# A DeltaNet encoder block on eight cores: the last value tiles in another order, and the first squares behind the weights' parts

## The chip, the cores and the metric

One Trainium2 chip, eight of its cores. Each core runs the same program on its own tokens; no data pass between the cores while they run. The time of a run is the device time of the slowest core, in microseconds (us). The kernel before took 306.13 us as the median of three runs (305.38 to 315.11).

## The reference, cut to what matters

One encoder layer on 512 tokens of width 1024. The part that the change touches is the beginning: a norm, a projection to keys and values, a short convolution and a chunked delta rule with four heads.

```
n     = rms_norm(h, g_mix)                       # needs the sum of squares over all 1024 features of a token
proj  = n @ w_in                                 # q, k, v, z, gates, ...
qkv   = silu(dwconv_centred(qkv, conv_qkv))      # three taps over positions
a     = where(strict, kb @ k.T * decay, 0)       # per chunk of 64 tokens
t_inv = triangular_solve(eye + a, eye)           # inverse of a unit triangular matrix per chunk
u, w  = t_inv @ vb, t_inv @ (kb * exp(g))
```

Behind it come the scan over the chunks, the output gate, a gated convolution beside it, a merge of the two, a squared-ReLU MLP of width 4096, a gated input embedding and a last norm.

## The kernel before, in words

Each core computes keys and values for all 512 tokens (as 8 chunks with a halo token on each side, 528 columns), the scan that leads to its own chunk, and then everything else for its own 64 tokens. The order of the work of all five queues is one list of steps, `SCHEDULE`, which `make_schedule` writes out by hand (line 186): TensorE (PE), VectorE (DVE), ScalarE (ACT) and GpSimd (POOL) each walk the same list and take from a step what is theirs, strictly in its order, with semaphores between the engines. SyncE (SP) only starts transfers: the weights come as a stream of slabs of 1 MB into 17 slots, and a slab is asked for when its slot comes free.

**The head.** The input x comes in four transfers of two pieces each (a piece is 128 features of all tokens), and the first weights in two halves. Keys and values are products of 32-bit numbers made from two parts, a rounded one and its rest: ACT makes `n_hi` of a piece (line 1117) and DVE the rest `n_lo` (line 1387); ACT makes `kv_hi` of a weight half (line 1130) and DVE `kv_lo` (line 1401). `two_parts j` does two pieces of x, `first_split i, h` the half h of the weights of tile i. Beside that the norm needs the sum of squares: `square j` squares two pieces on ACT (line 1123, two buffers take turns) and adds them up on DVE (line 1396). PE multiplies tiles 0 and 1 piece by piece (`kv i, k`, lines 743 to 745, three products each), and after piece 5 its step `sums` (lines 714 and 717, 32 matmuls of one column) waits for the last add. `roots` and `norm` (line 725) follow, with pieces 6 and 7 of the two tiles between the two on PE.

**The last value tiles.** There are eight tiles: 0 to 3 keys, 4 to 7 values. When PE has finished a tile, DVE scales it (`kv_norm`, line 1428); in `kv_conv` ACT takes the middle tap (line 1150), DVE adds the outer two (lines 1433 and 1434) and ACT applies SiLU (line 1152); in `tokens` PE transposes the tile in four blocks (line 774) into one PSUM bank, and DVE scales that into `v_tok` (line 1442). All value tiles use the same PSUM bank, so the transposes of tile 7 wait for the `v_tok` of tile 6.

Among these steps stands the inverse, which grows in levels and is done for two groups g of chunks: `grow g, l` and `join g, l` are 16 or 20 small matmuls on PE (line 811). After a `grow`, DVE copies the result (line 1584); after a `join`, ACT copies it (line 1192), DVE transposes it (line 1570) and ACT widens it (line 1202). `level l` is one large product with a mask on DVE (line 609). PE, which would wait for these, does pieces of the own-token projections between them: `unit j, k` (line 1020), two matmuls of 512 columns each on weights of the stream, and `halo j, r` (line 1036). `halo_make` prepares on POOL what `halo` needs. These pieces, and the last steps of the value tiles, wait in the list `dense`; `fill(n)` takes steps from its front until n units are done.

In the profile each of these matmuls of 32-bit numbers counts twice: a `grow` of 16 is x32 there, a `join` of 20 is x40, and a `unit` is x4.

## Time and profile before

| what | value |
|---|---|
| median of three runs | 306.13 us (305.38 to 315.11) |
| the profiled execution | 304.13 us |
| its span on the slowest core, core 5 | 302.4 us |
| spans of the other cores | 290.5 to 302.1 us |
| PE busy on core 5 | 276.9 us (92%) |
| DVE, ACT busy on core 5 | 123.3 us (41%), 101.4 us (34%) |
| weights and inputs read | 73.77 MB |
| PE's share of the chain of work that ended last | 73% |

A span runs from the first to the last instruction of a core. The profile shows the slowest core; the rows of other cores come from the same execution. "Granted clock" is the share of TensorE's full clock that was granted. Matmuls overlap, and their ends are modelled, so that the start of the next one tells more than a duration.

### The profile page before, as it was taken

The page shows a single profiled execution, that of the slowest core. Times are in us where ns is not written, and L with a number is a line of the kernel's source. Part 1 is how long each engine was busy: PE and PEld are TensorE (multiplying, and loading weights), DVE is VectorE, ACT ScalarE, POOL GpSimd, SP SyncE. Part 2 cuts the span into 40 slices and gives each one's busy share as a digit, 9 for nine tenths or more (in the row PEclk, how much of TensorE's full clock was granted, in tenths as well). Part 3 has the DMA queues.
Part 4 walks back from the last instruction along what each step waited for, and adds up shares of the span by engine and source line. Part 5 has one row for each costly group of instructions (what it writes and reads, how often), then busy time and mean ns, then how long its engine had stood idle before and what let it go on. Part 6 is the DMA issues. An engine that isn't in the chain of part 4 may idle for free.

```text
span 302.4 us, 5792 instructions; the slowest of 8 cores (290.5 to 302.4 us)
## 1 busy us (share of the span) xinstructions
PE 276.9 (92%) x2480; PEld 166.9 (55%) x2480; DVE 123.3 (41%) x275; ACT 101.4 (34%) x226; POOL 8.7 (3%) x19
## 2 busy tenths in 40 slices
PE   0689999999997999999999999999999999999772
PEld 0689899799984555656564666443333323333221
DVE  0885759499876345251326532322010000000224
ACT  3862659945343152823313114100111100000142
POOL 0000004000000000000500000000000000000000
PEclk9997999999999999999999999988888888888885
DMA  7999877040419998469979999999999999999301
GB/s 209 271 328 334 299 204 216 0 141 2 141 25 283 319 324 308 150 176 272 306 264 282 327 276 296 284 302 335 324 336 338 346 340 328 345 353 308 115 2 36
DMA packets 11834, 74.41 MB, mean 246 GB/s; under 512 B 1312, under 2 KB 1952, under 8 KB 3488
## 3 DMA queue, kind: packets, MB, share of 16 engines
q1 hardware_dynamic: 11808, 74.03, 77.0%
q8 instruction: 20, 0.33, 0.4%
q14 instruction: 6, 0.05, 0.0%
HBM read 73.77 MB, written 0.26 MB: 245 GB/s over the span
## 4 chain that ended last, share of the span: by engine, by line
PE 73%; DVE 10%; ACT 8%; DMA 3%; issue 3%; SPq 1%; DVEq 0%; ACTq 0%
PE dense L1020 42%; PE extra L811 6%; DMA ring_a<-stream 3%; PE dense L743 3%; PE extra L870 3%; PE extra L916 2%; PE dense L744 2%; PE dense L1061 2%; PE dense L745 2%; PE dense L1036 2%; PE extra L843 2%; PE extra L906 1%; DVE sq_x L1396 1%; DVE conv_t L1433 1%; DVE conv_t L1434 1%
## 5 line engine op out<-in xcount | busy, mean ns | idle before, releaser
L743 PE MATMUL dense<-n_hi,kv_hi 128*128 128x264 f32 x128 | 40.1, 313 | 11.2 <-DVE kv_lo L1401 10.4
L1020 PE MATMUL dense<-ring_a,k_t 128*64 128x512 f32 x80 | 42.9, 692 | 0.6 <-issue 0.6
L1020 PE MATMUL dense<-ring_b,k_t 128*64 128x512 f32 x88 | 39.3, 701 | 1.0 <-issue 1.0
L744 PE MATMUL dense<-n_lo,kv_hi 128*128 128x264 f32 x128 | 37.6, 294 | 0.0
L745 PE MATMUL dense<-n_hi,kv_lo 128*128 128x264 f32 x128 | 37.5, 293 | 0.0
L743 PEld LDWEIGHTS dense<-n_hi,kv_hi 128*128 128x128 f32 x128 | 25.5, 199 | 12.2 <-DVE kv_lo L1401 10.4
L811 PEld LDWEIGHTS extra<-ring_c 64*64 64x64 f32 x648 | 22.4, 135 | 10.7 <-issue 9.8
L1020 PE MATMUL dense<-ring_a,k_tok 128*64 128x512 f32 x48 | 25.8, 700 | 0.0
L744 PEld LDWEIGHTS dense<-n_lo,kv_hi 128*128 128x128 f32 x128 | 25.5, 199 | 0.2 <-issue 0.2
L745 PEld LDWEIGHTS dense<-n_hi,kv_lo 128*128 128x128 f32 x128 | 25.3, 198 | 0.0
L1020 PE MATMUL dense<-ring_a,n_own 128*64 128x512 f32 x80 | 25.2, 614 | 0.0
L811 PE MATMUL extra<-ring_c 64*64 64x32 f32 x648 | 24.4, 220 | 0.0
L1020 PE MATMUL dense<-ring_c,k_t 128*64 128x512 f32 x40 | 21.4, 681 | 0.6 <-issue 0.6
L1020 PE MATMUL dense<-ring_b,n_own 128*64 128x512 f32 x64 | 20.9, 614 | 0.3 <-ACT conv_t L1297 0.3
L1020 PEld LDWEIGHTS dense<-ring_b,k_t 128*64 128x64 f32 x88 | 11.1, 156 | 15.8 <-issue 15.8
L1297 ACT ACTIVATE conv_t<-dense 128x512 f32<-128x512 f32 x7 | 4.1, 594 | 44.4 <-PE dense L1020 42.1
L1746 DVE TENSOR_TENSOR h_t<-h_t,dense 128x256 f32<-128x256 f32 x4 | 1.7, 417 | 42.0 <-PE dense L1061 42.0
L1020 PEld LDWEIGHTS dense<-ring_a,k_t 128*64 128x64 f32 x80 | 11.6, 154 | 12.5 <-issue 12.5
L1020 PE MATMUL dense<-ring_b,k_tok 128*64 128x512 f32 x48 | 17.7, 700 | 0.0
L1020 PE MATMUL dense<-ring_c,k_tok 128*64 128x512 f32 x32 | 17.3, 699 | 0.0
L1202 ACT ACTIVATE ring_c<-ring_c,masks 128x320 f32<-128x320 f32 x20 | 10.0, 554 | 11.7 <-DVE ring_c L1564 7.0
L1020 PEld LDWEIGHTS dense<-ring_c,k_tok 128*64 128x64 f32 x32 | 5.0, 157 | 11.5 <-issue 11.5
(293 smaller groups left out, 405.5 us busy)
## 6 DMA issues: line engine op xcount, KB each, us to landing
ring_a<-stream SPq DMA_DIRECT2D x28, 1024.0 KB, 13.2
ring_b<-stream SPq DMA_DIRECT2D x27, 1024.0 KB, 12.1
ring_c<-stream SPq DMA_DIRECT2D x10, 1024.0 KB, 12.1
xn<-x_in SPq DMA_DIRECT2D x4, 528.0 KB, 10.0
ring_a<-stream SPq DMA_DIRECT2D x2, 512.0 KB, 8.3
ring_a<-stream SPq DMA_DIRECT2D x4, 256.0 KB, 25.0
masks<-masks_in SPq DMA_DIRECT2D x1, 800.0 KB, 16.3
h_t<-x_own SPq DMA_DIRECT2D x1, 256.0 KB, 16.2
```

What stands on the lines that cost most here:

```text
L743: mm(o, kv_hi[:, i % 2, w], n_hi[:, k, t], start=first_k, stop=False)
L744: mm(o, kv_hi[:, i % 2, w], n_lo[:, k, t], start=False, stop=False)
L745: last = mm(o, kv_lo[:, i % 2, w], n_hi[:, k, t], start=False, stop=last_k)
L811: last = mm(compact_bank(at)[half(e), i, :], lhs(half(e), i), rhs(half(e), i), start=True, stop=True)
L843: last = mm(o(h), lhs(h), rhs(h), start=start, stop=stop)
L870: last = mm(at_head(at, half(e))(h), lhs[half(e), b * H + h, :], rhs[half(e), b, h, :], start=True, stop=True)
L916: last = mm(step_bank(n, h), step_map[n][:, h, :], states[(n - 1) % 2][:, h, :], start=False, stop=h % 2 == 1)
L1020: last = mm(dense[half(e), j % 2, :], x, weights(*at), start=k == 0, stop=last_unit)
L1036: last = mm(dense[n * HALO_M:(n + 1) * HALO_M, j % 2, :], halo_t[:, k, :], slab(s)[:, at * PW:(at + 1) * PW], start=r == 0, stop=last_r)
L1061: last = nc.tensor.transpose(turned(j)[:, i * P:(i + 1) * P], src, ident)
L1202: last = A(of_group(tri_x, g)[:, :, quarter(h)], of_group(xt_c, g), ACT.Copy, scale=in_half[h])
L1297: A(tokens_of(j), src, ACT.Copy).then_inc(evac_s, 1)
```

## The change: two orders in the list of steps

No instruction is added or taken away, and no tile, buffer or wait is written anew; only the places of steps in `make_schedule` change. In the head the two `first_split` steps of a weight half come ahead of `square 0`, and from then on the squares of a pair of pieces come behind the parts of the next pair. Among the last value tiles, `tokens 6`, `kv_conv 7` and `halo_make` are put, in this order, directly behind `unit 0, 0`, and `fill` takes such steps along at once, so that they come ahead of `join 0, 2`; `tokens 7` then falls behind `unit 0, 2` and `join 1, 2`.

```
-    s = [("two_parts", 0), ("square", 0), ("first_split", 0, 0), ("first_split", 1, 0), ("two_parts", 1),
-         ("first_split", 0, 1), ("first_split", 1, 1), ("square", 1), ("two_parts", 2), ("square", 2),
-         ("two_parts", 3), ("square", 3)]
+    s = [("two_parts", 0), ("first_split", 0, 0), ("first_split", 1, 0), ("square", 0), ("two_parts", 1),
+         ("first_split", 0, 1), ("first_split", 1, 1), ("two_parts", 2), ("square", 1), ("two_parts", 3),
+         ("square", 2), ("square", 3)]
...
-    steps.insert(1, ("tokens", KV_TILES - 2))
-    steps.insert(3, ("tokens", KV_TILES - 1))
+    ahead = [("tokens", KV_TILES - 2), ("kv_conv", KV_TILES - 1), ("halo_make",)]
+    steps[1:1] = ahead
+    steps.insert(3 + len(ahead), ("tokens", KV_TILES - 1))
...
-              *last[4:6], ("tokens", H + 1), last[6], ("kv_conv", H + 2), last[7], ("kv_norm", H + 3), ("kv_conv", H + 3),
-              ("halo_make",), *steps]
+              *last[4:6], ("tokens", H + 1), last[6], ("kv_conv", H + 2), last[7], ("kv_norm", H + 3), *steps]
...
-        while dense and dense[0][0] == "evac":
+        while dense and (dense[0][0] == "evac" or dense[0] in ahead):
```

The order on PE at the last value tiles (line 811 with x20 is `join 0, 2`, with x16 `grow 1, 2` and then `join 1, 2`; line 774 is `tokens 6` and `tokens 7`; line 1020 are the units from `unit 0, 0` on):

```order
 L811 MATMUL extra<-ring_c 64x32 x16
 L1020 MATMUL dense<-ring_a,n_own 64x512 x2
-L811 MATMUL extra<-ring_c 64x32 x20
 L774 MATMUL extra<-masks,conv_t 128x128 x4
-L1020 MATMUL dense<-ring_a,n_own 64x512 x2
+L811 MATMUL extra<-ring_c 64x32 x20
+L1020 MATMUL dense<-ring_a,n_own 64x512 x4
+L811 MATMUL extra<-ring_c 64x32 x16
 L774 MATMUL extra<-masks,conv_t 128x128 x4
-L1020 MATMUL dense<-ring_a,n_own 64x512 x2
-L811 MATMUL extra<-ring_c 64x32 x16
```

The transposes of tile 6 moved ahead of `join 0, 2`; between them and the transposes of tile 7 there now stand two joins and two units, where one unit stood.

The order on DVE at the same place (line 1428 is `kv_norm 7`, 1433 and 1434 the outer taps of tile 7, 1570 the transposes behind `join 0, 2` and `join 1, 2`, 609 is `level 3`):

```order
 L1428 TENSOR_TENSOR sq_x<-dense,rs 128x528
-L1433 SCALAR_TENSOR_TENSOR conv_t<-sq_x,cols,conv_t 128x512
-L1434 SCALAR_TENSOR_TENSOR conv_t<-sq_x,cols,conv_t 128x512
-L1570 STREAM_TRANSPOSE ring_c<-ring_c 128x320
-L1442 TENSOR_TENSOR v_tok<-extra,k_cols 128x4x128 x2
-L609 TENSOR_TENSOR ring_c<-ring_c,masks 128x1280
-L1570 STREAM_TRANSPOSE ring_c<-ring_c 128x320
+L1442 TENSOR_TENSOR v_tok<-extra,k_cols 128x4x128
+L1433 SCALAR_TENSOR_TENSOR conv_t<-sq_x,cols,conv_t 128x512
+L1434 SCALAR_TENSOR_TENSOR conv_t<-sq_x,cols,conv_t 128x512
+L1570 STREAM_TRANSPOSE ring_c<-ring_c 128x320
+L609 TENSOR_TENSOR ring_c<-ring_c,masks 128x1280
```

`v_tok` of tile 6 moved from behind the first transpose of line 1570 to ahead of the taps of tile 7; that of tile 7 now comes behind both transposes and behind the mask product.

The order on DVE in the head (from the first rests of x to the first step of `roots`, line 1409):

```order
 L1387 SCALAR_TENSOR_TENSOR n_lo<-xn,cols,n_hi 128x528 x2
+L1401 TENSOR_TENSOR kv_lo<-ring_a,kv_hi 128x512 x2
 L1396 TENSOR_TENSOR sq_x<-sq_x 128x528
+L1387 SCALAR_TENSOR_TENSOR n_lo<-xn,cols,n_hi 128x528 x2
 L1401 TENSOR_TENSOR kv_lo<-ring_a,kv_hi 128x512 x2
 L1387 SCALAR_TENSOR_TENSOR n_lo<-xn,cols,n_hi 128x528 x2
-L1401 TENSOR_TENSOR kv_lo<-ring_a,kv_hi 128x512 x2
 L1396 TENSOR_TENSOR sq_x<-sq_x 128x528 x2
 L1387 SCALAR_TENSOR_TENSOR n_lo<-xn,cols,n_hi 128x528 x2
-L1396 TENSOR_TENSOR sq_x<-sq_x 128x528 x2
-L1387 SCALAR_TENSOR_TENSOR n_lo<-xn,cols,n_hi 128x528 x2
-L1396 TENSOR_TENSOR sq_x<-sq_x 128x528 x2
+L1396 TENSOR_TENSOR sq_x<-sq_x 128x528 x4
```

The adds of a pair moved behind the rests of the next pair, so that four of the seven adds stand together at the end; ACT's squares (line 1123) moved in the same way behind `n_hi` (line 1117) and `kv_hi` (line 1130). The orders of POOL and SP did not change.

## Rows read from the trace of the kernel before

**Rows 1.** The page, part 2, core 5: granted clock and DMA in 40 slices, tenths.
```profile
PEclk9997999999999999999999999988888888888885
DMA  7999877040419998469979999999999999999301
```
**Rows 2.** Spans of all cores and their mean granted clock.
```profile
core 4: 302.1 us, clock 0.929
core 5: 302.4 us, clock 0.923
core 6: 293.5 us, clock 0.993
```
**Rows 3.** Who waited for whom, PE of core 0: total us, times, longest.
```profile
PE dense L1020 <- DMA ring_b<-stream: 2.2, 1, 2.2
```
**Rows 4.** Timeline, core 5, last value tiles: start us, us, instruction [idle before it].
```profile
90.15 0.63 ACT L1152 ACTIVATE conv_t<-conv_t 128x512 f32<-128x512 f32 x1 [1.61 <-DVE conv_t L1434]
90.88 1.35 PE L811 MATMUL extra<-ring_c 64*64 64x32 f32 x40
91.92 0.75 DVE L1433 SCALAR_TENSOR_TENSOR conv_t<-sq_x,cols,conv_t 128x512 f32<-128x512 f32 x1 [0.79 <-ACT conv_t L1150]
92.17 0.66 PE L774 MATMUL extra<-masks,conv_t 128*128 128x128 f32 x4
92.75 1.08 PE L1020 MATMUL dense<-ring_a,n_own 128*64 128x512 f32 x4
93.49 0.63 ACT L1152 ACTIVATE conv_t<-conv_t 128x512 f32<-128x512 f32 x1 [1.60 <-DVE conv_t L1434]
94.02 0.42 ACT L1192 ACTIVATE ring_c<-extra 128x320 f32<-128x320 f32 x1
94.47 0.51 DVE L1570 STREAM_TRANSPOSE ring_c<-ring_c 128x320 f32<-128x320 f32 x1 [1.02 <-ACT ring_c L1192]
94.91 0.65 DVE L1442 TENSOR_TENSOR v_tok<-extra,k_cols 128x512 f32<-128x512 f32 x1
95.71 0.63 PE L774 MATMUL extra<-masks,conv_t 128*128 128x128 f32 x4 [1.87 <-DVE v_tok L1442]
96.98 1.48 DVE L609 TENSOR_TENSOR ring_c<-ring_c,masks 128x1280 f32<-128x1280 f32 x1
```
**Rows 5.** Busy time by stretch, core 5; the last three: granted clock, DMA share, GB/s.
```profile
240.00:250.00 10.00, 10.00 (x42) 3.46 (x40) 0.69 (x1) 1.28 (x2) 0.00 (x0) 0.81 1.01 346
```
**Rows 6.** Timeline, core 5, the head.
```profile
8.91 1.13 ACT L1130 ACTIVATE kv_hi<-ring_a 128x512 fp32r<-128x512 f32 x2
12.87 1.15 ACT L1130 ACTIVATE kv_hi<-ring_a 128x512 fp32r<-128x512 f32 x2 [1.25 <-DMA ring_a<-stream]
20.32 1.52 DVE L1396 TENSOR_TENSOR sq_x<-sq_x 128x528 f32<-128x528 f32 x2
21.99 1.09 PE L714 MATMUL extra<-ones,sq_x 128*66 128x1 f32 x16 [1.31 <-DVE sq_x L1396]
23.57 0.59 PE L743 MATMUL dense<-n_hi,kv_hi 128*128 128x264 f32 x1
28.09 1.05 PE L725 MATMUL extra<-rs,ones 66*128 66x264 f32 x4
```
**Rows 7.** Timeline, core 2, the same place.
```profile
21.73 1.09 PE L714 MATMUL extra<-ones,sq_x 128*66 128x1 f32 x16 [0.45 <-DVE sq_x L1396]
23.32 0.39 PE L743 MATMUL dense<-n_hi,kv_hi 128*128 128x264 f32 x1
26.36 1.05 PE L725 MATMUL extra<-rs,ones 66*128 66x264 f32 x4
```
**Rows 8.** Timeline, core 4, the same place.
```profile
11.00 1.15 ACT L1130 ACTIVATE kv_hi<-ring_a 128x512 fp32r<-128x512 f32 x2 [1.09 <-DMA ring_a<-stream]
23.18 1.06 PE L714 MATMUL extra<-ones,sq_x 128*66 128x1 f32 x16
```
**Rows 9.** Timeline, core 6, ACT, the third pair of pieces.
```profile
16.32 1.36 ACT L1117 ACTIVATE n_hi<-xn,cols 128x528 fp32r<-128x528 f32 x2 [1.21 <-DMA xn<-x_in]
```

## The prediction

> **What bounds the kernel now.** I read the spans first: cores 4 and 5 set the end, some 9 us behind core 6 [rows 2]. Then the page's slices: PE's granted clock is 9 or more in tenths up to slice 28 of 40 (some 210 us), but for a 7 in the fourth (23 to 30 us), and 0.8 from there on, while the DMA share falls to 4 to 6 tenths in slices 17 and 18, at 121 to 136 us [rows 1]; so the stream of weights is not the limit in the middle. The busy times by stretch show the tail on core 5: PE is busy without a gap (10.00 of 10.00 us) at a granted clock of 0.81, with the DMA at its full share as well [rows 5]. In the list of waits, PE of core 5 waits for no slab at all; core 0, at full clock, does, once for 2.2 us [rows 3]. So on the core that sets the end PE's own order of work is the path from its first matmul to the last, and a wait that leaves PE leaves the end too. PE's two waits that the change aims at are both in the timeline: 1.87 us ahead of the transposes of tile 7 [rows 4], and 1.31 us ahead of the sums of squares [rows 6].
>
> **The value tiles.** Before, the chain of the 1.87 us is this [rows 4]: SiLU of tile 7 (93.49, 0.63 long) stands on ACT ahead of the copy behind `join 0, 2` (94.02); DVE's transpose waits for that copy (94.47); `v_tok` of tile 6 stands behind the transpose (94.91 to 95.56); and the transposes of tile 7 wait for `v_tok`, since both tiles use one PSUM bank (95.71). The SiLU of tile 7 has nothing to do with tile 6; it is in the way only by ACT's order.
>
> Now the same place in the new order, each step by its row:
> - Transposes of tile 6: PE is free for them at 90.88, where the join started. They need the SiLU of tile 6, which ends at 90.15 + 0.63 = 90.78. From the end of `v_tok` (95.56) to PE's start (95.71) a handover took 0.15 us, so they start at about 90.93: 0.05 us lost. The slack here is nothing, so every later end of that SiLU would cost PE its full amount.
> - `v_tok` of tile 6 then runs at about 91.6 to 92.3, ahead of the first outer tap, which began at 91.92. The taps and the SiLU of tile 7 move back by 0.3 to 0.4 us, to an end at 94.5. The copy and the transpose behind `join 0, 2` move back as much, to an end of about 95.3.
> - The mask product of `level 3` (1.48 us) no longer stands behind two `v_tok`: it runs at about 95.2 to 96.7 instead of 96.98 to 98.46.
> - PE meanwhile has 0.58 us of transposes (92.17 to 92.75), the join at 1.29 (90.88 to 92.17), two units of 1.0 each and the smaller join at 1.3 at most: 90.93 + 0.58 + 1.29 + 2.0 + 1.3 = 96.1. The transposes of tile 7 then need the SiLU of tile 7 (94.5 + 0.15) and `v_tok` of tile 6 (92.3): 1.4 us of slack. One unit on, at 97.7, `grow 0, 3` needs the mask product (96.7 + 0.15): 0.85 us of slack.
>
> The wait goes and no other takes its place: 1.87 - 0.05 = 1.8 us, on every core alike, since the code and the durations are alike. `halo_make` runs on POOL, which waits for the last product of tile 7 and for nothing that moves; SP's transfers are asked for when PE lets go of a slab, so they follow PE. In the tail the same 1.8 us of work may fall on the other side of the fall to 0.81; then it is worth up to 1.8 / 0.81 = 2.2 us. I take 1.8, as the fall may as well follow the work.
>
> **The head.** On ACT two squares (1.1 us) leave the place ahead of `kv_hi`, on DVE one add (1.52 / 2 = 0.76 us) leaves the place ahead of `kv_lo`. Where the weights have landed by then, the first matmul comes up to 0.8 us earlier; core 5's first `kv_hi` waited for nothing at 8.91, so it gets between 0 and 0.8 [rows 6]. Core 4's waited 1.09 us for its half [rows 8] and gets nothing.
>
> But the early start isn't on the path. PE had finished its first six pieces and waited 1.31 us for the last add when the sums began at 21.99 [rows 6]. From the second weight half on (12.87) both ACT and DVE do the same twelve operations each in another order, and DVE ends with adds as before; the last ones now take turns with ACT's two buffers, a handover or two of about 0.05 us. So the sums of core 5 come 0 to 0.1 us later, and its early start turns into a longer wait: 1.3 + 0.8 = 2.1 us at most. On core 4 the squares and the add of the first pair ran in the hole that the weights left; they leave it and join the row ahead of the sums, at a price between 0 and 0.76 us (one add), where the sums followed PE's own work without idling (23.18) [rows 8]; I take the middle, 0.4. PE then goes on in a fixed order (24 matmuls of pieces 6 and 7, norm), so a later sum is a later everything.
>
> **The sum.** Core 5: 302.4 + 0.1 - 1.8 = 300.7; core 4: 302.1 + 0.4 - 1.8 = 300.7 us. The profiled execution took 304.13, its span 302.4; the change of the slowest span is -1.7. The median of the runs shown is 306.13, 2.0 above the profiled execution; **306.1 - 1.7 = 304.4 us**.
>
> **The rivals.**
> - *The clock falls behind the sums on a core that kept it so far.* Core 5, whose fourth slice shows the 7 [rows 1], waited 1.31 us ahead of the sums, and its 24 matmuls behind them took 28.09 - 23.57 = 4.52 us [rows 6]; core 2 waited 0.45 us, and the same took 26.36 - 23.32 = 3.04 us [rows 7]. PE before a sum gets idler by up to 0.8, so core 2's wait becomes up to 1.25. The price is 1.48 us. Against it: core 5, which sets the end, has paid already, and core 4 had no wait there. If it strikes a core that sets the end, 1.48 of the 1.7 is gone: 305.9. The Trainium skill ("TensorE: Matmul & The Clock Gate", Part 1, What's actually happening) speaks for this rival and against the change: the lower clock is the default, and only activity lifts it. By that rule more waiting ahead of 32 matmuls of one column is a risk on each core; the two cores above agree with it.
> - *The squares get stuck behind a late piece of x* (the other side). Core 6 waited 1.21 us for the third pair of pieces, until 16.32 [rows 9]. Before, the squares of the second pair ran in that hole; now they stand behind the late pair, in ACT's row and DVE's. It decides as soon as that pair lands later than DVE is done with the rests of the second weight half: from there on the pair of adds (1.52 us, [rows 6]) is no longer hidden and the sums come 1.5 later. PE, with a wait like core 2's, then waits 0.45 + 1.5 = 1.95 us, more than core 5 did, and the clock falls too: 1.5 + 1.5 - 1.8 = +1.2, 307.3 us, slower. Against it: of the four cores with rows here one shows it, and it isn't one that sets the end; x lands at another time in each execution.
> - *The stream swallows it.* If all cores kept their clock, PE would wait for slabs at the end, as core 0 does, and a gain in the middle only counts if SP asks for slabs earlier. The DMA share of 4 to 6 tenths at 121 to 136 us says that it does, as transfers then wait for PE and not the other way round. If not: 306.1.
> - *No slack at the transposes of tile 6*: a SiLU later by x costs x. On core 5 it's 0.05; half the gain would need 0.9, more than a whole SiLU, for which nothing in the trace speaks. It stays inside the range.
>
> **How the numbers follow.** Forecast, both steps as written: 0.6, 304.4, with its own range from 302.8 (2.2 in place of 1.8, and 1.2 for the spread of the runs, of which two lie 0.75 apart) to 305.2. The clock falls on the slowest: 0.15, 305.9. Late x and clock: 0.13, 307.3. The stream swallows it: 0.07, 306.1. Something else: 0.05. The range takes in all of these but the last: 302.0 to 307.5. About 2% (6.1 us) is what a measurement of this kernel can tell from no change; none of these cases reaches it, so within 2% gets 0.92, and the rest is for runs at another granted clock in the tail: faster 0.05, slower 0.03.
>
> **What would show it.** Right: PE's list of waits has no `v_tok` row at line 774; `tokens 6` directly behind the first unit; the first `halo` about 1.8 us earlier against the end of the last value product; the sums at 22 to 23.6 us as before, with a longer wait for the add on cores whose weights came early. Wrong: a wait at line 774 for the SiLU, or at line 811 for the mask product or the widened copy, of over 0.3 us; sums earlier by more than 0.3 us; or a core 4 or 5 whose PE waits for slabs.

## The result, and the profile after

The changed kernel took **296.19 us** (median of four executions, 295.89 to 301.81); the kernel before, beside it, 306.96 us (305.38 to 315.11). The ratio is 0.9684 with a 95% interval of 0.9646 to 0.9721: faster by 2.8 to 3.5%. The forecast was 304.4, in a range of 302.0 to 307.5; the time lies 6 us below the range's lower end. Ratios here compare undisturbed executions alone, and an execution with one late core of the eight mostly counts as disturbed; so in the experiments the medians of all executions, and the spans of single cores, stand beside them.

Spans and mean granted clocks of the changed kernel's cores, of the profiled execution (295.92 us), three of eight lines:
```profile
core 0: 292.4 us, clock 0.982
...
core 5: 294.1 us, clock 0.971
...
core 7: 293.8 us, clock 0.972
```
No core stands out as cores 4 and 5 did at 302 us [rows 2]. The page, part 2, of its slowest core, core 5 (granted clock and DMA in 40 slices, tenths):
```profile
PEclk9996899999999999999999999999999999998895
DMA  7999909203131999772995969879999999999911
```
The row of 8s of the kernel before, which starts at slice 27 (some 197 us) [rows 1], is gone, and that is most of the difference between these two profiled executions. Before, cores 4 and 5 ran their last 100 us at 0.81 and ended at least 8.6 us behind the other six, which ended at 290.5 to 293.5 us; the eight cores of the changed kernel ended at 289.7 to 294.1. Nothing here shows that the change took the 8s away: none of the 17 other profiles, of old orders or new, has 0.81 over the last 100 us, and a late pair comes to the changed kernel too: in its execution of 301.81 us cores 0 and 1 ended at 299.8 and 300.0 us, at mean clocks of 0.929 and 0.924, as cores 4 and 5 did before (0.929 and 0.923 [rows 2]). The fourth slice is lower than before, 6 for 7. That is the head, and it is the price of half of the change.

**The value tiles**, timeline of core 5 (start us, us, instruction, [idle before it]), which answers to [rows 4]:
```profile
93.77 0.63 ACT L1152 ACTIVATE conv_t<-conv_t 128x512 f32<-128x512 f32 x1 [1.61 <-DVE conv_t L1434]
94.51 0.66 PE L774 MATMUL extra<-masks,conv_t 128*128 128x128 f32 x4
95.20 0.69 DVE L1442 TENSOR_TENSOR v_tok<-extra,k_cols 128x512 f32<-128x512 f32 x1 [0.45 <-PE extra L774]
96.38 1.94 PE L1020 MATMUL dense<-ring_a,n_own 128*64 128x512 f32 x8
97.37 0.63 ACT L1152 ACTIVATE conv_t<-conv_t 128x512 f32<-128x512 f32 x1 [1.86 <-DVE conv_t L1434]
98.80 1.45 DVE L609 TENSOR_TENSOR ring_c<-ring_c,masks 128x1280 f32<-128x1280 f32 x1
99.53 0.66 PE L774 MATMUL extra<-masks,conv_t 128*128 128x128 f32 x4
```
The transposes of tile 7 start at 99.53 without idle time: their SiLU ended at 98.00, their `v_tok` at 95.89. The wait of 1.87 us is gone and none has taken its place. From `unit 0, 0` to the start of `grow 0, 3` the same work took 9.70 us before (89.87 to 99.57) and takes 7.63 now (93.50 to 101.13), 2.1 us less; 1.8 was forecast.

**The head**, timeline of core 5 of the kernel before (one line, where DVE makes the rests of the second weight half; the rest is [rows 6]), then of core 5 and of core 3 of the changed kernel:
```profile
13.53 1.29 DVE L1401 TENSOR_TENSOR kv_lo<-ring_a,kv_hi 128x512 fp32r<-128x512 f32 x2 [1.06 <-ACT kv_hi L1130]
```
```profile
14.69 1.29 DVE L1401 TENSOR_TENSOR kv_lo<-ring_a,kv_hi 128x512 fp32r<-128x512 f32 x2 [1.42 <-ACT kv_hi L1130]
15.87 1.36 ACT L1117 ACTIVATE n_hi<-xn,cols 128x528 fp32r<-128x528 f32 x2 [0.69 <-DMA xn<-x_in]
20.80 3.14 DVE L1396 TENSOR_TENSOR sq_x<-sq_x 128x528 f32<-128x528 f32 x4
24.08 1.57 PE L714 MATMUL extra<-ones,sq_x 128*66 128x1 f32 x16 [2.86 <-DVE sq_x L1396]
31.70 1.05 PE L725 MATMUL extra<-rs,ones 66*128 66x264 f32 x4
```
```profile
15.61 1.29 DVE L1401 TENSOR_TENSOR kv_lo<-ring_a,kv_hi 128x512 fp32r<-128x512 f32 x2
20.96 3.14 DVE L1396 TENSOR_TENSOR sq_x<-sq_x 128x528 f32<-128x528 f32 x4
24.24 1.09 PE L714 MATMUL extra<-ones,sq_x 128*66 128x1 f32 x16 [0.31 <-DVE sq_x L1396]
28.87 1.05 PE L725 MATMUL extra<-rs,ones 66*128 66x264 f32 x4
```
DVE now ends with four adds in a row (3.14 us) instead of two (1.52). PE waits for the last one 2.86 us on core 5; on the eight cores the wait is between nothing and 3.0 us. The longer row by itself is not what PE waits for, since the adds left other places: from the rests of the second weight half to the end of the last add DVE took 8.31 us before (13.53 to 21.84 on core 5) and takes 8.49 on core 3 (15.61 to 24.10). On core 5 it takes 9.25 (14.69 to 23.94), as ACT waited 0.69 us for the third pair of pieces of x; on cores 0 and 7, with such waits of 1.31 and 1.79 us, it takes 9.86 and 10.36. Both cores shown begin the sums at about the same time, but from there to the norm core 5 takes 7.6 us and core 3 takes 4.6. The stretches of core 5 name the reason; the last three columns are granted clock, DMA share and GB/s:
```profile
20.00:24.00 4.00, 1.22 (x11) 1.01 (x9) 3.62 (x6) 1.91 (x4) 0.56 (x1) 1.00 1.01 322
24.00:28.00 4.00, 3.92 (x38) 3.92 (x39) 0.87 (x6) 0.31 (x2) 0.00 (x0) 0.56 1.03 350
28.00:32.00 4.00, 4.00 (x22) 3.96 (x21) 2.53 (x7) 1.06 (x1) 0.00 (x0) 0.58 0.97 332
```
The clock falls behind the idle time to about half. So the head lost, and yet the median fell by 10.8 us (306.96 to 296.19) where the value tiles had been priced at 1.8. The experiments look for the rest.

### The profile page after: what moved, and what is told of

Its sections match the earlier page's. It is cut to its first block, busy times and chain, and to the rows that moved or that the text cites. A ratio compares the mean times of both kernels' runs of the same rounds, so it can differ in the third digit from the quotient of the medians.

```text
span 294.1 us, 5792 instructions; the slowest of 8 cores (289.7 to 294.1 us)
## 1 busy us (share of the span) xinstructions
PE 265.7 (90%) x2480; PEld 166.0 (56%) x2480; DVE 123.3 (42%) x275; ACT 101.5 (35%) x226; POOL 9.0 (3%) x19
## 4 chain that ended last, share of the span: by engine, by line
PE 66%; DMA 14%; DVE 8%; ACT 7%; issue 3%; SPq 1%; DVEq 0%; ACTq 0%
PE dense L1020 31%; DMA ring_b<-stream 10%; PE extra L811 7%; DMA xn<-x_in 4%; PE dense L743 3%; PE extra L870 3%; PE dense L744 3%; PE dense L745 3%; PE extra L916 2%; PE dense L1036 2%; PE extra L843 2%; PE dense L1061 2%; PE extra L906 1%; DVE sq_x L1396 1%; ACT junk L1164 1%
## 5 line engine op out<-in xcount | busy, mean ns | idle before, releaser
L1020 PE MATMUL dense<-ring_a,k_t 128*64 128x512 f32 x80 | 35.9, 596 | 0.6 <-issue 0.6
L1020 PE MATMUL dense<-ring_b,k_t 128*64 128x512 f32 x88 | 32.3, 594 | 1.0 <-issue 1.0
L1020 PE MATMUL dense<-ring_a,k_tok 128*64 128x512 f32 x48 | 21.4, 594 | 1.3 <-DMA ring_a<-stream 1.3
L1020 PE MATMUL dense<-ring_c,k_t 128*64 128x512 f32 x40 | 18.3, 596 | 0.6 <-issue 0.6
L1020 PEld LDWEIGHTS dense<-ring_b,k_t 128*64 128x64 f32 x88 | 9.8, 137 | 12.6 <-issue 12.6
L1020 PEld LDWEIGHTS dense<-ring_a,k_t 128*64 128x64 f32 x80 | 10.3, 137 | 10.0 <-issue 10.0
L1020 PE MATMUL dense<-ring_c,k_tok 128*64 128x512 f32 x32 | 14.4, 594 | 0.0
L1020 PEld LDWEIGHTS dense<-ring_b,k_tok 128*64 128x64 f32 x48 | 4.9, 152 | 12.8 <-issue 9.7
```

What stands on the lines that cost most here:

```text
L1020: last = mm(dense[half(e), j % 2, :], x, weights(*at), start=k == 0, stop=last_unit)
```

## The experiments

They ran in four groups, each on one chip beside the kernel before. Since the time of an execution is that of its slowest core, one late core of eight decides it; the table therefore counts cores over all executions of a kernel. The lower quartile is the span that a quarter of these cores stay under: it tells of the quiet cores, those that kept their clock, and the last two columns tell of the late ones. Left out are three times the four cores of a die, where all four lay above 299 us (two in group 1's kernel before, one in `e6_wait`); in group 4 cores 4 to 7 alone are counted, as the others ran at a lower clock in nearly every execution of every kernel. No profile shows where the executions that were left out lost their time.

| group, kernel | median of all (range), executions | lower quartile of the cores' spans | cores above 297, up to 303.5 us | cores above 303.5 us |
|---|---|---|---|---|
| 1, before | 307.50 (301.68–326.43), 18 | 292.8 | 33 of 136 | 10 |
| 1, `e1_tiles` | 297.54 (293.39–300.93), 6 | 289.5 | 5 of 48 | 0 |
| 1, `e2_head` | 305.96 (297.91–316.50), 7 | 293.6 | 8 of 56 | 6 |
| 1, `e3_after` | 299.29 (296.10–302.30), 6 | 291.3 | 4 of 48 | 0 |
| 1, `e4_tiles_fill` | 301.83 (300.82–302.71), 14 | 291.5 | 52 of 112 | 0 |
| 2, before | 307.71 (299.01–314.02), 9 | 292.5 | 12 of 72 | 8 |
| 2, `e5_dense` | 303.14 (297.89–304.22), 5 | 293.8 | 5 of 40 | 0 |
| 2, `e6_wait` | 302.33 (298.74–334.14), 5 | 294.9 | 11 of 36 | 0 |
| 2, `e7_tiles_beside` | 301.39 (295.88–305.01), 5 | 291.6 | 4 of 40 | 0 |
| 2, `e8_after_beside` | 298.71 (297.61–303.67), 5 | 293.9 | 2 of 40 | 0 |
| 3, before | 307.70 (298.86–314.90), 15 | 294.2 | 39 of 120 | 11 |
| 3, `e9_tiles` | 298.17 (297.38–301.25), 5 | 292.2 | 3 of 40 | 0 |
| 3, `e10_after` | 300.84 (298.36–303.42), 12 | 292.8 | 28 of 96 | 0 |
| 3, `e11_early` | 297.88 (296.45–298.38), 5 | 290.2 | 0 of 40 | 0 |
| 3, `e12_clump` | **295.23** (294.79–296.06), 5 | 289.5 | 0 of 40 | 0 |
| 4, before | 309.42 (305.42–322.29), 9 | 292.2 | 2 of 36 | 1 |
| 4, `e13_before` | 310.25 (306.24–316.96), 3 | 291.5 | 0 of 12 | 1 |
| 4, `e14_clump_old` | 303.75 (300.52–318.28), 7 | 290.7 | 2 of 28 | 0 |
| 4, `e15_clump_after` | 299.87 (293.91–303.11), 7 | 289.0 | 0 of 28 | 0 |
| 4, `e16_clump` | 297.12 (296.34–301.70), 7 | 287.5 | 0 of 28 | 0 |

Of the 460 counted cores of kernels with the old value tiles and their wait, 37 ended above 303.5 us; of the 636 of kernels with the new tiles, or with the wait filled (`e6_wait`, which has the new tiles and a wait put back, among them), none did.

### The two halves of the change apart

`e1_tiles` has the second and third piece of the change's diff alone (value tiles), `e2_head` the first alone (head), `e3_after` all of it. `e4_tiles_fill` is `e1_tiles` with two steps of piece 6 ahead of the sums:
```
-    s += [("sums",), ("roots",), ("kv", 0, KD - 2), ("kv", 0, KD - 1), ("split", 2), ("kv", 1, KD - 2), ("kv", 1, KD - 1),
+    s += [("kv", 0, KD - 2), ("kv", 1, KD - 2), ("sums",), ("roots",), ("kv", 0, KD - 1), ("split", 2), ("kv", 1, KD - 1),
```


> Only the new order of the last value tiles; the head as before. Theory A (the fall of the granted clock to 0.81 in the tail comes and goes with the execution, not with the order; the change itself is worth under 1%): before and this kernel both show executions in which all cores keep their clock, the fastest of before at 294 to 297 us, and this kernel 1.0 to 1.9 us faster than those. Theory B (the new order of the value tiles keeps two cores out of 0.81): before stays at 304 to 308, this kernel at 294 to 297, ratio 0.965 to 0.975. Theory C (the new head does that): this kernel stays with before at 302 to 306.

> Only the new head; the value tiles as before. Theory A: no faster than before in executions where all cores keep their clock; the sums come 0 to 1.5 us later and on cores that waited over 1 us ahead of them the clock falls, so 0 to 3 us slower. Theory B: with before at 304 to 308, or slower. Theory C: this kernel at 294 to 298 while before stays at 304 to 308.

> The changed kernel again, beside its two halves. Theory A: 294 to 297 us in undisturbed executions, and within 1% of before's undisturbed ones. Theories B and C: ratio 0.965 to 0.972 again, before without one execution under 300.

> The new order of the value tiles, the head as before, and piece 6 of tiles 0 and 1 ahead of the sums on PE. If PE's wait ahead of the sums and the lower clock behind it cost what the trace says (0.2 to 1.3 us of wait, 1.5 us of lower clock on a core that waits over 1 us), this one is 0 to 1.5 us faster than the value tiles alone, and PE's wait for the last add is under 0.3 us; if the sums come later by the 1.5 us of the piece and the chain behind them sets the norm, it is up to 0.7 us slower than the value tiles alone.

Measured: the value tiles alone gave a ratio of 0.971 (0.9642 to 0.9778), the whole change 0.9847 (0.9753 to 0.9941), the tiles with the fill 0.9976 (0.9933 to 1.002); the head alone gave no ratio and stayed at a median of 306 us, beside 307.5 for the kernel before. That the value tiles are the whole gain, and that the new head gives part of it back, is the likelier reading; the intervals of the first two ratios overlap, but the two later pairs (`e10_after` against `e9_tiles`, `e15_clump_after` against `e16_clump`) point the same way, by 2.7 and 2.8 us of the medians. The ratio of `e3_after` lies outside what was expected, 0.965 to 0.972, and `e1_tiles` came out at theory B's ratio, though its profile speaks against theory B's mechanism, as cores 4 to 7 ran at 0.81 there between some 210 and 250 us, with a break. That the fill lost 4 us against `e1_tiles` was not foreseen. In its profile PE waited ahead of the sums on no core, and yet six of the eight cores (1 and 3 to 7) ran at half clock from between 27 and 32 us to between 47 and 51 us.

The profile of `e2_head`, which has the old value tiles, showed what the gain may be made of. Timeline and stretches of its core 0, which ended at 304.6 us while core 3 ended at 294.6:
```profile
96.39 1.08 PE L1020 MATMUL dense<-ring_a,n_own 128*64 128x512 f32 x4
99.35 0.72 PE L774 MATMUL extra<-masks,conv_t 128*128 128x128 f32 x4 [1.88 <-DVE v_tok L1442]
100.00 1.98 PE L1020 MATMUL dense<-ring_a,n_own 128*64 128x512 f32 x4
```
```profile
100.00:105.00 5.00, 5.00 (x39) 2.80 (x40) 2.33 (x3) 0.44 (x1) 0.00 (x0) 0.50 0.97 300
...
115.00:120.00 5.00, 5.00 (x48) 2.74 (x46) 1.92 (x3) 0.71 (x2) 0.00 (x0) 0.50 0.48 177
120.00:125.00 5.00, 5.00 (x46) 2.27 (x42) 0.30 (x1) 1.18 (x3) 0.00 (x0) 0.64 0.31 102
```
A unit takes 1.08 us ahead of the wait and 1.98 behind it, and the granted clock stays at half (1.2 of 2.4 GHz) for over 20 us. **The wait at the tile-7 transposes doesn't only cost 1.9 us; on some cores it also costs the clock.**

### The fall in the kernel before itself

`e13_before` is the kernel before, unchanged, profiled once more.

> The kernel before, unchanged, for one more profile. Theory A (a clock fall behind the idle time ahead of the tile-7 transposes sets the end of most executions): 300 to 313 us, and the core with the longest span shows 0.50 for 5 to 25 us from about 97 us on, or for 15 us and more in the head, while the others show 1.00 there. Theory B (the tail at 0.81 sets the end, as in the first profile): the longest core shows 1.00 from 96 to 130 us and 0.8 behind 200 us.

Measured: 306.24 us, core 0 last at 304.4. Timelines of core 0 and of core 2 of the same die (span 295.6), with the first matmuls of the own query (line 843), some 45 us on:
```profile
97.62 0.63 PE L774 MATMUL extra<-masks,conv_t 128*128 128x128 f32 x4 [1.87 <-DVE v_tok L1442]
98.17 1.89 PE L1020 MATMUL dense<-ring_a,n_own 128*64 128x512 f32 x4
100.00 2.35 PE L811 MATMUL extra<-ring_c 64*64 64x32 f32 x32
...
144.70 0.68 PE L843 MATMUL extra<-q_t,k_t 128*64 128x64 f32 x8
```
```profile
99.09 0.63 PE L774 MATMUL extra<-masks,conv_t 128*128 128x128 f32 x4 [1.87 <-DVE v_tok L1442]
99.65 1.08 PE L1020 MATMUL dense<-ring_a,n_own 128*64 128x512 f32 x4
100.66 1.35 PE L811 MATMUL extra<-ring_c 64*64 64x32 f32 x32
...
136.82 0.68 PE L843 MATMUL extra<-q_t,k_t 128*64 128x64 f32 x8
```
Both cores wait 1.87 us for the same thing. Core 0 then runs at half clock (its row 100.00:105.00 shows 0.50, core 2's 1.00), core 2 doesn't. Core 0 was 1.47 us ahead (97.62 to 99.09) and is 7.88 behind at the query: the fall cost it 9.35 us, five times the wait. Theory A held. Over the four profiles with the old value tiles, 7 of 32 cores fell there, for 3 to 24 us (three in `e2_head`, four in `e13_before`, none in the first profile of before and none in `e14_clump_old`); in the 13 profiles of kernels that have the new tiles or a filled wait, and no wait put back, 0 of 104. Of the eight cores that ended above 297 us in those four profiles, five had fallen there, among them the only two above 303.5. What decides whether a core falls isn't known. The first profile of before, on which the prediction rests, was one in which none of the eight cores fell.

### Filling the wait, and putting it back

`e5_dense` leaves the kernel before as it is, but for products into a free bank ahead of the old tile-7 transposes; `e6_wait` is `e1_tiles` with a wait there.
```
             def tokens(i):
+                if i == KV_TILES - 1:                                    # e5_dense
+                    for at in 2 * unit_matmuls(0, 1):
+                        mm(dense[0:C, 1, :], n_own[:, at[1], 1:1 + C], weights(*at), start=True, stop=True)
+                if i == KV_TILES - 1:                                    # e6_wait
+                    pe.wait_ge(tri_s[1], 3)
                 pe.wait_ge(silu_s, i + 1)
```


> The kernel before with its old orders, and eight extra 512-column products into a free bank (2.0 us at full clock, two passes of a unit's four of 1.0 us) put on TensorE where it stood idle for 1.88 us ahead of the tile-7 transposes. They compute nothing that is used; the output is unchanged. Theory A (the idle time ahead of the tile-7 transposes lowers TensorE's clock on single cores for up to 22 us, and these cores set the end): the transposes come at most 0.3 us later than before, no core shows 0.50 between 96 and 125 us, the executions above 302 us vanish and the median falls from about 307 to 294 to 300. Theory B (what counts is the wait's own length, or the place of the value tiles in the order): nothing on the path has become shorter, so 302 to 308 as before, with cores of 298 to 310 us.

> The new order of the value tiles with the old head (the kernel that ran at 293.4 to 300.9 us), plus one wait on TensorE ahead of the tile-7 transposes, for ScalarE's widened inverse of group 1 that it made idle for about 2.4 us by the trace. Nothing else is changed. Theory A (idle time there lowers the clock): cores show 0.50 for several us behind the wait and spans of 298 to 310 us come back; median 301 to 309, at least 5 us above the kernel without the wait. Theory B (the wait costs its own length): plus 0 to 2.4 us, median 295 to 300, and the clock between 96 and 125 us stays at 1.00 on every core.

Measured, `e5_dense`: the products took longer than expected, timeline of core 2:
```profile
93.82 1.08 PE L1023 MATMUL dense<-ring_a,n_own 128*64 128x512 f32 x4
94.73 3.60 PE L766 MATMUL dense<-ring_a,n_own 128*64 128x512 f32 x8
98.25 0.66 PE L777 MATMUL extra<-masks,conv_t 128*128 128x128 f32 x4
```
So the transposes came 4.43 us behind the unit's start instead of 2.96 on core 5 of the kernel before [rows 4]: 1.5 us of path were *added*, as the lower quartile shows (293.8 against 292.5). Even so the median fell by 4.6 us, though the ranges of five and nine executions overlap; in its profile no core fell at this place, and none of 40 ended above 303.5 us, against 8 of 72. Here a longer path with a busy TensorE did no worse than a shorter one with a wait, and its late cores were less late. The forecast of 294 to 300 missed all the same: cores still ended at 299 to 302.4. The profile shows why for one of them; core 1 lost its clock in the *head*, from 32 us on.

Measured, `e6_wait`, core 5:
```profile
98.39 0.66 PE L776 MATMUL extra<-masks,conv_t 128*128 128x128 f32 x4 [2.29 <-ACT ring_c L1204]
98.97 1.47 PE L1022 MATMUL dense<-ring_a,n_own 128*64 128x512 f32 x4
100.37 2.35 PE L813 MATMUL extra<-ring_c 64*64 64x32 f32 x40
```
```profile
100.00:104.00 4.00, 4.00 (x50) 2.41 (x48) 0.49 (x1) 0.00 (x0) 0.00 (x0) 0.50 1.01 328
```
The wait of 2.3 us brought the fall back on 7 of the 8 cores, for 3 to 7 us, right behind it; the clock part of theory A holds. The median of 302.33 us lies in theory A's range too, but `e1_tiles` was not run on this chip. Beside `e7_tiles_beside`, which has no such wait and was, the lower quartile is 3.3 us higher (294.9 against 291.6) and the median 0.9. The late cores did not come back: no counted core of 36 came above 303.5 us, as the falls were short. Why the clock comes back after 3 to 7 us here and after up to 24 us in the old order isn't settled.

### The head: filling its wait

`e7_tiles_beside` is `e1_tiles` with the following in `sums`, `e8_after_beside` the changed kernel with the same and 16 in place of 8. What the products make is never read.
```
+                def beside(n):
+                    for _ in range(n):
+                        mm(extra[:, 3, 0:XC // 2], kv_hi[:, 1, 0:P], n_hi[:, 0, 0:XC // 2], start=True, stop=True)
+                beside(8)
                 pe.wait_ge(ones_s, 1)
...
                     mm(extra[0:CW, 1, c:c + 1], sq_x[:, 0, c * CW:(c + 1) * CW], ones[:, 0:1], start=True, stop=True)
+                    beside(c % 4 == 3)
```


> The new order of the value tiles with the old head, plus sixteen extra 264-column products of the head's own operands into a free bank: eight ahead of the sums of squares and one after every fourth of the sums' 32 one-column products. They add 16 x 0.12 = 1.9 us at full clock, and nothing uses them. Theory A (what is left of the spread up to 300.9 us comes from the clock falling behind the sums' idle time and one-column products): no core at 0.50 between 26 and 54 us, executions 293 to 297, none at 300; it would be the best version. Theory B (the sums do not set the clock, their length does): the later sums cost 0 to 1.9 us and the executions at 300 stay, median 297 to 300. Theory C (extra work in the head is swallowed by the slab stream, and the 300s come from the end of the program): same as without it, 293 to 301.

> The changed kernel with extra 264-column products of the head's own operands into a free bank, 16 ahead of the sums of squares (1.9 us at full clock, about its wait of 0.2 to 2.9 us) and 8 between the sums' one-column products (1.0 us). Nothing uses them. Theory A (the new head's longer wait for the squares lowers the clock on some cores for up to 26 us): with the wait filled no core stays at 0.50 between 26 and 52 us, and the executions at 299 to 302 vanish: 293 to 297. Theory B (the later sums cost their own length only): 1 to 3 us more than the changed kernel, 297 to 302.

Measured: 301.39 and 298.71 us, with cores at up to 303.2 and 301.9. In the profiled executions no core ran at half clock for more than some 4 us; in others some cores ended late, and where they lost it wasn't recorded. So the fill did not mend the head, and theory A's numbers missed. That nothing but the idle time ahead of the sums lowers the clock falls with it: in the profile of `e7_tiles_beside` PE waited ahead of the sums on no core, and three (1, 3 and 4) still fell for some 3 us behind them. The late core of `e3_after`, core 4 (span 297.9), shows another part of the cause; line 756 holds the 16-column products of the input with the gate weights:
```profile
22.53 1.25 PE L714 MATMUL extra<-ones,sq_x 128*66 128x1 f32 x16 [2.20 <-DVE sq_x L1396]
29.02 1.25 PE L725 MATMUL extra<-rs,ones 66*128 66x264 f32 x4
30.21 1.25 PE L756 MATMUL extra<-cols,xn 128*64 128x16 f32 x32
33.39 1.04 PE L756 MATMUL extra<-cols,xn 128*64 128x16 f32 x16
...
46.36 1.04 PE L756 MATMUL extra<-cols,xn 128*64 128x16 f32 x16
```
```profile
34.00:38.00 4.00, 4.00 (x36) 3.69 (x34) 2.66 (x9) 2.37 (x4) 0.00 (x0) 0.50 0.57 213
...
46.00:50.00 4.00, 4.00 (x30) 3.73 (x30) 0.61 (x3) 0.46 (x2) 0.00 (x0) 0.50 0.10 16
50.00:54.00 4.00, 4.00 (x26) 4.00 (x26) 2.73 (x6) 2.55 (x4) 0.00 (x0) 0.71 0.95 387
```
PE is busy 4.00 of 4.00 us and stays at 0.50 as long as such light products stand between the dense ones, one group to each step of key tile 2; some 5 us after the last of them, at about 52 us, the clock is back. The late core 1 of `e5_dense`, with the old head, shows the same from 32 to 52 us. In the 13 profiles of kernels with this mixture, 11 of 104 cores stood at 0.50 at 36 us, six of them in `e4_tiles_fill`, and came back between 47 and 53 us. The next runs move these products.

### Moving the light products of the head

`e9_tiles` and `e10_after` repeat `e1_tiles` and the changed kernel. `e11_early` and `e12_clump` are `e1_tiles` with the same light products elsewhere. `e12_clump`:
```
+    s += [("small", 0), ("small", 1)]
     for k in range(0, KD - 2, 2):
...
-          ("norm",), ("kv_norm", 0), ("small", 0), ("small", 1), ("kv_norm", 1), ("kv_conv", 0), ("kv_conv", 1), ("own_norm",)]
+          ("norm",), ("kv_norm", 0), *(("small", k) for k in range(2, KD)), ("kv_norm", 1), ("kv_conv", 0), ("kv_conv", 1), ("own_norm",)]
-    beside = {2: {k: [("small", k + 2)] for k in range(KD - 2)},
+    beside = {2: {},
```
`e11_early` has the first line too, `small 2` and `small 3` behind the norm, and `small k + 4` beside step k of key tile 2, for k below 4.

> The new order of the value tiles with the old head once more, on a chip beside the changed kernel and two new heads. Theory A (the value tiles are the whole gain; the new head only trades one cause of late cores for another): at or below the changed kernel, 293 to 301, no core above 303.5 us. Theory B (the new head brings part of the gain): 1 to 3 us above the changed kernel.

> The changed kernel once more. Theory A (the new head's longer wait for the squares costs something on some cores): 296 to 302, not below the new value tiles alone. Theory B (the new head helps): below them by 1 to 3 us.

> The new order of the value tiles, the old head, and the eight light products of the input with the 16 gate columns (16 matmuls of 16 columns per depth) moved two places earlier: depths 0 and 1 ahead of the first projection, where TensorE stands idle for the first kv_lo until 10 to 12 us, 2 and 3 behind the norm, 4 to 7 beside the first four steps of key tile 2; its last four steps run with no light work between them. Same work in all. Theory A (light work between the dense steps keeps a fallen clock down until 47 to 52 us; and it costs path): 1.1 us off TensorE's path, a fallen core recovers by about 42 us instead of 52, so the executions at 298 to 303 lose 3 to 5 us: 291 to 298. Theory B (the slab stream sets the end of undisturbed cores): lowest times as without it, 293. Theory C (the early light products delay the first projection, or change nothing in the clock): 294 to 302.

> As the kernel with two light products early, but depths 2 to 7 all stand in one row behind the norm, and key tile 2 runs eight dense steps with nothing between. Theory A (dense work lifts the clock, light work does not): cores may fall to 0.50 in the row of light products, but each is back at 1.00 within 5 us of key tile 2's start, by 42 us; no core above 297 us; executions 292 to 298 with little spread. Theory B (a long row of light products takes the clock of every core, and the recovery costs more than the mixture did): lowest 296, median 298 to 302.

Measured: `e12_clump` is the best kernel, 294.79 to 296.06 us, at a ratio of 0.9733 (0.9681 to 0.9784); the changed kernel beside it took 298.36 to 303.42 (1.0011, 0.9915 to 1.0107: by its ratio no faster than the kernel before, whose median of all executions is 6.9 us higher), the value tiles alone 297.38 to 301.25 (0.9854, 0.9758 to 0.9951), `e11_early` 296.45 to 298.38 (0.9832, 0.9755 to 0.991). On core 6 of `e12_clump` the head's clock does fall, and one sees it come back:
```profile
29.96 4.21 PE L757 MATMUL extra<-cols,xn 128*64 128x16 f32 x96
34.10 0.59 PE L744 MATMUL dense<-n_hi,kv_hi 128*128 128x264 f32 x1
...
38.80 0.29 PE L744 MATMUL dense<-n_hi,kv_hi 128*128 128x264 f32 x1
```
```profile
34.00:38.00 4.00, 4.00 (x21) 3.96 (x20) 2.91 (x10) 2.40 (x4) 0.00 (x0) 0.50 0.62 236
38.00:42.00 4.00, 4.00 (x32) 4.00 (x32) 1.93 (x5) 2.06 (x5) 0.00 (x0) 0.92 0.69 236
```
All 96 entries of the light products take 4.21 us in one row, and from 34.10 dense work runs without a break: 0.22 us from one matmul to the next at half clock, 0.12 from 38.80 on. The core has its clock back 4.6 us after the light work ends, some 13 us sooner than core 4 of `e3_after`, and ended at 293.0. In the four profiles with this row (`e12_clump` and the three runs of the next section) five of 32 cores fell there, and all were back between 36 and 41 us. Part of the gain over `e9_tiles` isn't the clock: `e11_early` and `e12_clump` both put the first two groups of light products where PE stood idle, and the lower quartile falls from 292.2 to 290.2 and 289.5. What the row itself brings is read from `e12_clump` against `e11_early`: 295.23 against 297.88 us, with ranges that don't overlap. In `e11_early` the mixture is two steps shorter; its late core, core 4 (295.5), came back between 46 and 48 us instead of by 42, and its times reach 0.4 us over theory A's. For `e12_clump` theory A held in each number.

### The two places once more, with the better head

`e14_clump_old` is the kernel before, `e15_clump_after` the changed kernel, each with the three lines of `e12_clump`; `e16_clump` repeats `e12_clump`.

> The old order of the value tiles with the old head's squares and weights, but with the light products in the places that gave 294.8 to 296.1 us beside the new value tiles (depths 0 and 1 ahead of the first projection, 2 to 7 in a row behind the norm). Theory A (two separate places lose the clock, and this mends only the head's): cores of 303 to 312 us remain, executions 299 to 312, median 302 to 309; the new value tiles are then worth 7 to 13 us at this head. Theory B (the head was the main cause of the late cores): 295 to 299.

> The changed kernel (new value tiles, new order of squares and weights) with the light products in the same places, so that it differs from the 294.8 to 296.1 us kernel by the new order of squares and weights alone. Theory A (with dense work right behind them, a later sum of squares costs its own wait and a short recovery, no more): 295 to 299, 0 to 2.5 us above the kernel with the old squares. Theory B (the new order loses the clock for long whatever follows): executions at 299 to 303 as in the changed kernel.

> The best kernel so far once more (new value tiles, old squares and weights, light products moved), beside the one with the new squares. It should give 293 to 297 again with no core above 297 us; if it shows executions of 299 and more, the earlier five were luck.

Measured: with the old value tiles 303.75 us, with the new ones 297.12, with the new squares too 299.87. On cores 4 to 7 the highest spans were 302.1, 292.9 and 292.0, the lower quartiles 290.7, 287.5 and 289.0. So at a head in which the clock recovers, the new value tiles are still worth 6.6 us by the medians, a little under what theory A gave, and 3.2 by the quartiles; in the profile of `e14_clump_old` no core fell at the wait, so that this run doesn't show the fall itself. The new squares and weights cost 1.5 by the quartiles and 2.8 by the medians. `e16_clump` itself didn't keep its forecast: it ran to 301.7, with cores of 298.0 to 299.9 among the four that ran at a lower clock.

## Why the prediction was wrong, by its own steps

- **The order of the value tiles: each step came out nearly as written.** Tile 6's transposes start at 94.51 right behind the SiLU's end at 94.40; tile 7's have 1.5 us of slack, 1.4 with the handover of 0.15 us that the forecast counted (forecast 1.4); the mask product ends at 100.25, and `grow 0, 3` stands behind the unit that runs from 100.12 to 101.13: 0.9 us, 0.7 with the handover (forecast 0.85).
- **The term of 1.8 us for that wait is the step that failed.** The prediction says "the wait goes and no other takes its place: 1.87 - 0.05 = 1.8 us, on every core alike". On a quiet core that holds in kind: the lower quartiles fall by 3.3 us (292.8 to 289.5) and 2.0 (294.2 to 292.2). But behind the same wait, 7 of 32 cores lost half their clock (core 0 of `e13_before` lost 9.35 us by it), and with eight cores in a run the late one sets the time in most executions. The term for the clock behind this wait was put at nothing, and it was the larger one: medians with the new value tiles are 9.5 to 10.0 us lower. That the 10.8 us of the result itself come from such falls is carried over from these runs: the executions of the kernel before that stood beside it left no profile, and the one profile that the prediction had shows no fall at this place. The prediction weighed the clock's fall behind the sums alone. The rule that it cites there (the Trainium skill, "TensorE: Matmul & The Clock Gate", Part 1, What's actually happening: the lower clock is the default, activity lifts it) bears on any wait; `e13_before`, with 1.08 and 1.89 us for the same unit behind the same wait, agrees on core 0; core 2, with the same wait, kept 1.08.
- **"So on the core that sets the end PE's own order of work is the path" rested on one execution.** It took 304.13 us, its late cores ran at 0.81 in the tail [rows 2, 5], and none of its cores had fallen in the middle. The 302.4 us from which the sum starts were thus the span of a core with such a tail, which none of the 17 other profiles shows over the last 100 us. (The 0.8 starts at slice 27 and not behind 28; nothing in the sum hangs on it.) The three runs of before lay between 305.38 and 315.11, all above the profiled one: most of that spread came from something the profile did not show, and the prediction put 1.2 us of it into a range. That was the hint.
- **The head: the sign was right, the size too small.** Forecast +0.1 on core 5 and +0.4 on core 4, with a wait of 2.1 us at most; measured were waits of up to 3.0 us, and on quiet cores +1.8 (`e3_after` against `e1_tiles`), +0.6 (`e10_after` against `e9_tiles`) and +1.5 us (`e15_clump_after` against `e16_clump`). That both engines do the same operations in another order held where x was in time, 8.49 us of DVE for 8.31; the longer wait of core 5 comes from a late x, two points on, and behind it the clock fell. How the cost on the quiet cores splits between the two isn't worked out.
- **The rival that the clock falls behind the sums came true**, though not as the whole of the story: core 5 took 7.6 us to the norm where core 3 took 4.6. Its price of 1.48 us was too low where light products follow; `e3_after`'s core 4 ran at half clock until about 52 us. Still the changed kernel won: by the medians above, the fall that it removes was the dearer one.
- **The rival that the squares get stuck behind a late piece of x came true on several cores.** On cores 5, 0 and 7 ACT waited 0.69, 1.31 and 1.79 us for the third pair, and DVE's row to the last add took 9.25, 9.86 and 10.36 us; on cores 3, 4 and 6 it took 8.49. Over the six profiles with the new order of the squares, 18 of 48 such rows took over 9.0 us, up to 10.8; with the old order 4 of 96 did, 9.2 at most. The prediction gave it 0.13 and a slower kernel; by the medians, what was saved in the middle outweighed it.
- **The stream swallows it** isn't decided. PE of core 5 waits 2.2 and 1.3 us for slabs in the changed kernel, where it waited for none before, but before it ran its tail at 0.81. On the six cores that kept their clock PE waited 3.8 to 4.5 us for slabs before, and the eight cores wait 2.5 to 4.0 now, which gives no sign that a quicker middle is waited for at the end. (Core 0 of the kernel before waited three times, 4.4 us in all, and not once for 2.2 [rows 3].)

## What to carry to other kernels

Price a wait on TensorE by what the clock does behind it, over several executions and all cores: a wait of 1.9 us cost 9 us on one core that fell, and the spread of the run times showed it before any profile did. Behind a place where the clock can fall, put dense work in one piece and the light matmuls in a row of their own, since mixed evenly they kept a fallen core at half clock for some 20 us. On eight cores, look at the slowest core of each execution: a change that makes each core a little slower can still bring the median down, as the filled wait did (303.1 us against 307.7, five and nine executions with overlapping ranges).

## What the runs showed of the hardware beyond that

- A core fell to half clock while its neighbour with the same wait of 1.87 us did not; which one falls changes from one profile to the next (cores 0, 1 and 2 in `e2_head`; cores 0, 1, 3 and 6 in `e13_before`; none in `before`).
- The level of 0.81 can come to two neighbouring cores of a die and not to the other two: in `e16_clump` cores 0 and 1 show 0.81 from 68 to 80 us while cores 2 and 3 show 1.00. In `e13_before` all four cores of that die show it at 70 to 82 us. The Trainium skill ("TensorE: Matmul & The Clock Gate", Part 1) tells of a peak-current limit that takes a whole die to 13/16; the level agrees with these rows, the whole die agrees with `e13_before` and not with `e16_clump`.
- Eight entries of 64-row products into the same 64 rows took 3.60 us (line 766 of `e5_dense`), while a unit's four, whose products go to both halves of the rows, take 1.08: 0.45 us against 0.27 each.
